# A transformer trunk in fp32r: lines of the moving tensors 540 floats apart in place of 576, and a pad before the weights

## What was changed

The lines of the four moving tensors stand 540 floats (2160 bytes) apart in place of 576 (2304 bytes). Still only the first 528 of a line are used. A tensor of 32 floats that nothing uses is put between act_l and raw. With it, everything from raw on starts 40 x 36 x 4 - 128 = 5632 bytes lower. No instruction is added, removed or reordered.

```diff
-    ROW = -(-L // 64) * 64
+    ROW = L + 12
...
         xl = sb("xl", [P, KD, ROW], F32R)[:, :, 0:L]
         act_h = sb("act_h", [P, PART[0], ROW], F32R)[:, :, 0:L]
         act_l = sb("act_l", [P, PART[0], ROW], F32R)[:, :, 0:L]
+        weight_pad = sb("weight_pad", [P, 32])
         raw = sb("raw", [P, 2, UNITW])
         wh = sb("wh", [P, 2, UNITW], F32R)
         wl = sb("wl", [P, 2, UNITW], F32R)
```

## The program it belongs to

```python
D_MODEL, D_FF, SEQ, N_META, DEPTH = 1024, 2816, 512, 16, 2

def swiglu(x, w_gate, w_up, w_down):
    return (jax.nn.silu(x @ w_gate) * (x @ w_up)) @ w_down

def reference(x, meta_tokens, ...):
    h = jnp.concatenate([meta, x], axis=1)
    for layer in range(DEPTH):
        last = layer == DEPTH - 1
        h = h + 0.5 * swiglu(rmsnorm(h, norm_ff1[layer]), ff1_w_gate[layer], ff1_w_up[layer], ff1_w_down[layer])
        hn = rmsnorm(h, norm_mix[layer])
        if layer % 2 == 0:
            mix = conv_ssm_mixer(hn, even_w_in[idx], ..., even_w_out[idx])
        else:
            mix = window_attention(hn, attn_w_qkv[idx], ..., attn_w_o[idx], real_queries_only=last)
        if last:
            h = h[:, N_META:]
        h = h + mix
        h = h + 0.5 * swiglu(rmsnorm(h, norm_ff2[layer]), ff2_w_gate[layer], ff2_w_up[layer], ff2_w_down[layer])
    return h
```

## Baseline

| | |
|---|---|
| time, median of 2 | 1881.63 us (1880.82 to 1882.45) |
| profiled execution: its own time, its span | 1882.0 us, 1880.0 us |
| TensorE matmul busy | 1865.3 us (99%), 13887 instructions |
| VectorE, ScalarE, GpSimd busy | 955.1, 599.6, 350.8 us |
| granted TensorE clock | 0.998 |
| DMA | 188.29 MB, mean 100 GB/s |

### One profiled run, no edit

One profiled execution on the slowest core, in us unless ns is written; L12 is line 12 of the kernel. 1 busy time (PEld: TensorE's weight loads), 2 busy tenths in 40 slices (PEclk: granted clock), 3 DMA queues, 4 the chain that ended last, 5 costly groups with the idle time before them and its releaser, 6 DMA issues.

```text
span 1880.0 us, 33855 instructions
## 1 busy us (share of the span) xinstructions
PE 1865.3 (99%) x13887; PEld 1765.6 (94%) x13887; DVE 955.1 (51%) x1077; ACT 599.6 (32%) x707; POOL 350.8 (19%) x629
## 2 busy tenths in 40 slices
PE   8999999999999999999999999999999999999999
PEld 8999999999999999999999999999988788888887
DVE  5444356568765443344564443445556654434443
ACT  5222222332243222222342222223456442222232
POOL 2888889414330000000000000000012000000000
PEclk9999999999999999999999999999999999999999
DMA  7332444547523332433243323322321233333423
GB/s 183 90 84 84 142 147 128 163 126 185 137 69 90 90 84 84 120 82 83 70 126 90 84 84 101 90 81 71 112 73 46 62 96 92 92 94 104 110 70 87
DMA packets 330785, 188.29 MB, mean 100 GB/s; under 512 B 8152, under 2 KB 323832, under 8 KB 330712
## 3 DMA queue, kind: packets, MB, share of 16 engines
q1 hardware_dynamic: 323296, 166.81, 32.0%
q0 software_dynamic: 7088, 20.38, 4.0%
q10 hardware_dynamic: 328, 0.07, 0.0%
HBM read 174.91 MB, written 11.14 MB: 99 GB/s over the span
## 4 chain that ended last, share of the span: by engine, by line
PE 95%; DVE 2%; issue 1%; ACT 1%; DMA 1%; ACTq 0%; POOL 0%; SPq 0%; DVEq 0%
PE ps L799 78%; PE ps L1015 5%; PE ps L1057 2%; PE ps L1126 2%; PE ps L1076 1%; PE ps L1265 1%; PE ps L1227 1%; DMA raw<-in_ff_w_down 1%; PE ps L844 1%; PE ps L1167 0%; PE ps L976 0%; PE ps L975 0%; PE ps L966 0%; DVE r L1592 0%; DVE wl L1563 0%
## 5 line engine op out<-in xcount | busy, mean ns | idle before, releaser
L799 PE MATMUL ps<-xh,wh 128*128 128x264 f32 (+1 forms) x2432 | 557.7, 299 | 0.3 <-DVE t_a L1616 0.2
L799 PE MATMUL ps<-xh,wl 128*128 128x264 f32 (+1 forms) x2432 | 556.6, 298 | 0.0
L799 PE MATMUL ps<-xl,wh 128*128 128x264 f32 (+1 forms) x2432 | 556.6, 298 | 0.0
L1563 DVE TENSOR_TENSOR wl<-raw,wh 128x2048 fp32r<-128x2048 f32 x171 | 398.3, 2329 | 173.6 <-ACT wh L1276 173.6
L1276 ACT ACTIVATE wh<-raw 128x2048 fp32r<-128x2048 f32 x172 | 327.5, 1904 | 248.6 <-PE ps L799 205.7
L799 PEld LDWEIGHTS ps<-xh,wh 128*128 128x128 f32 x2432 | 384.9, 188 | 15.3 <-issue 1.4
L799 PEld LDWEIGHTS ps<-xl,wh 128*128 128x128 f32 x2432 | 384.8, 188 | 13.8 <-issue 0.2
L799 PEld LDWEIGHTS ps<-xh,wl 128*128 128x128 f32 x2432 | 384.8, 188 | 13.8
L799 PE MATMUL ps<-act_h,wh 128*128 128x264 f32 (+1 forms) x1232 | 282.2, 298 | 1.2 <-DVE wl L1563 1.2
L799 PE MATMUL ps<-act_h,wl 128*128 128x264 f32 (+1 forms) x1232 | 281.6, 298 | 0.0
L799 PE MATMUL ps<-act_l,wh 128*128 128x264 f32 (+1 forms) x1232 | 281.5, 298 | 0.0
(11 more groups left out here) (308 smaller groups left out, 1681.3 us busy)
## 6 DMA issues: line engine op xcount, KB each, us to landing
raw<-in_ff_w_gate SPq DMA_DIRECT2D x88, 512.0 KB, 4.0
raw<-in_ff_w_up SPq DMA_DIRECT2D x87, 512.0 KB, 5.2
raw<-in_ff_w_down SPq DMA_DIRECT2D x64, 384.0 KB, 4.0
raw<-in_ff_w_down SPq DMA_DIRECT2D x64, 320.0 KB, 3.7
raw<-in_even_w_in SPq DMA_DIRECT2D x16, 512.0 KB, 5.3
raw<-in_attn_w_qkv SPq DMA_DIRECT2D x12, 512.0 KB, 4.4
raw<-in_even_w_out SPq DMA_DIRECT2D x8, 512.0 KB, 4.5
raw<-in_attn_w_o SPq DMA_DIRECT2D x8, 512.0 KB, 4.6
```

The source lines that it names most:

```text
L799: last = nc.tensor.matmul(ps[:, 2 * pair + hf, 0:nh], w[:, slot, b * P:(b + 1) * P], x[:, k0 + k, c0 + hf * nh:c0 + (hf + 1) * nh], start= ...
L1563: v.tensor_tensor(wl[:, c % 2, :], raw[:, c % 2, :], wh[:, c % 2, :].bitcast(F32), ALU.subtract).then_inc(wl_ready, 1)
```

## Expected

The prediction took TensorE to bound the kernel almost everywhere, with only matmul spacing open to change. It summed no terms: no real change was likeliest, 1878 us, range 1822 to 1912, between a 58 us gain (1824) and a 44 us loss (1926).

## On the chip

Run time went up by 1.2%.

| | before | after |
|---|---|---|
| time, median | 1881.63 us (2 runs) | 1904.15 us (1903.34 to 1904.96, 2 runs) |
| ratio, 95% interval | | 1.0118 (1.0093 to 1.0142) |
| span of the profiled execution | 1880.0 us | 1902.9 us |
| granted TensorE clock | 0.998 | 0.998 |
| instructions | 33855 | 33855 |

A forecast was written before the change was run, and what follows sets the result against it.

The forecast's parts named there:

- TensorE bounds the kernel: Almost everywhere, through one matmul helper in long unbroken pieces; only the 120 and 227 ns per matmul could move.
- The 116 us above the column time: Helper's 9408 short and 1584 long matmuls: about 94 + 22 us above column time, the most better placing could give.
- a fixed cost of swapping weights: Matmul helper: the excess over column time comes from swapping weights, not placing, so new addresses leave it alone.
- the spacing of 0.24 us a pair: Kernel before: matmul pairs kept 0.24 us at many distances from their weights, taken as evidence for a fixed cost.
- the forecast of no real change: Whole kernel: likeliest 1878 us; within 2% given 0.56.
- breaking up the pattern: Matmul helper: if half the excess is a conflict that 2160-byte lines break up, 58 us go, 1824 us; one in four.
- The way to slower: Odd 16-byte starts or new weight clashes cost 4 ns on each of 10992 matmuls: 44 us, 1926 us; over 2% slower 0.18.

## Afterwards

### Why the prediction was wrong

The main cause: TensorE's matmuls run at a spacing that depends on where the moving lines lie against the weights, and the change took both out of the fastest placing of all that were run. Call distance the address of a weight block less that of the line it multiplies, modulo 256 bytes. The kernel before had it at 0 for every line and block (224 for the second half of a short line, which is read 1056 bytes on). Lines of 2160 bytes against weight blocks of 512 spread it over steps of 16 bytes. A matmul of 264 columns went from 120.0 to 121.5 ns and one of 512 from 226.7 to 231.5 ns. In the shared matmul helper that is 9408 x 1.5 = 14 us and 1584 x 4.8 = 8 us. Read from the chains, the four FFNs lost 19.5 us (their matmuls lost about 1.2 more, but a wait for weights of that length is gone) and the two mixers 4.0 us, and the start was 0.6 us shorter; that makes the 22.9 us of span. That the distance is one cause is shown by shifts that leave both strides as they were. With all lines as before, moving the weights by 128 bytes made the kernel 1919.6 us and moving them by 256 bytes left it at 1881.8 us. With every moving line 16 bytes further in, the kernel took 1907.2 us; with the weights moved by the same 16 bytes too, 1886.4 us. That is not the whole cause of the change's loss. With lines of 2160 bytes, each line put at distance 0 to its own block by spacing the weights out, the kernel still took 1907.6 us, short matmuls 121.1 ns (122.7 in up tiles, which stood at 128) and long ones 232.3 ns.

Point by point:

- **TensorE bounds the kernel, and the change adds no instruction and no wait, so only the rate of the matmuls can move the time.** Right. Before and after have 33855 instructions, a granted clock of 0.998, which is the 2.4 GHz level, and no wait over 3.6 us on TensorE. VectorE's busy time moved by 0.8 us and ScalarE's by 0.1 us, beside the chain. The loss is spread over all stages: 9.3 us in the two middle FFNs (6336 short matmuls), 7.0 us in the last one (1584 long ones).
- **The 116 us above the column time are a fixed cost of swapping weights, since the spacing of 0.24 us a pair did not vary with place, and new addresses leave it alone.** This step failed, and the forecast of no real change with it. The evidence was a sample with almost no variation in it: the many distances of the kernel before are only two modulo 256 bytes, 0 and 224. The prediction said that only two occur and still gave 0.56 to a time within 2% of before and 0.26 to a gain. The spacing has a part that depends on place: it went from 120.0 to 121.5 ns and from 226.7 to 231.5 ns with the change, and 120.0 ns is the best value that any of ten placings gave; the worst gave 123.3.
- **If placing matters, breaking up the pattern gains up to 58 us.** Wrong in sign. It was assumed that a constant distance might be a constant conflict. At distance 0 it is the reverse: the shift of 128 bytes cost 38.7 us, of 16 bytes 26 us, and no kernel with several distances came under 1904 us. The 10 ns above the 110 ns of columns stay where they are in the best case; no run here took any of it away.
- **The way to slower: 4 ns on each of 10992 matmuls, 1926 us.** Right in kind, as it named new clashes with the weights beside odd starts, and too large for short matmuls by a factor of 2.7: 1.5 ns on each short one and 4.8 ns on each long one. The other half of it, that starts at odd multiples of 16 bytes cost, holds for long matmuls only: with distances kept and all lines and weights 16 bytes in, short ones stayed at 120.0 ns and long ones went from 226.7 to 230.0. The time of 1904.15 us lay inside the range of 1822 to 1912, but that is the width of the range and not its mechanism: most of the chance inside it stood for no change, and the interval of the ratio, 1.0093 to 1.0142, leaves 1 out.

The Trainium skill, "SBUF — State Buffer", section "SBUF: two separate sides", says that on the engine side only the port pair shared by VectorE and GpSimd causes contention and that TensorE never waits on anyone. The traces do not contradict this for other engines: before the change every gate and up tile of the second and third FFN but the first two takes 5760 ns, whatever VectorE, ScalarE and the DMA do. But a reader who takes it to mean that addresses do not matter to TensorE is corrected by the 38.7 us of 128 bytes.

The Trainium skill, "TensorE: Matmul & The Clock Gate", section "Back-to-back issue gap", gives columns / 2.4 + 2.5 ns for a single matmul's gap at the full clock; an estimate by that page is 112.5 ns for 264 columns and 215.8 ns for 512. This stream, with a weight load for each matmul, shows 120.0 and 226.7 ns at best, and the measurement decides.

What stays open. First, the mechanism. The weight loads run while the matmul before them streams (in the trace a load starts every 0.12 us, as the matmuls do), so that a clash of the two reads would fit; no counter shows it, and the runs show only the dependence on the distance. Second, the part that does not hang on a line's own weights. With lines of 528 floats and the weight blocks spaced so that each distance is 0 modulo 256, short matmuls took 121.4 ns and the kernel 1903.0 us; packed weights gave 122.4 ns and 1913.1 us. Long matmuls took 231.7 ns in both, so for them nothing shows that a distance of 0 helps once the lines are off steps of 256 bytes. One candidate is the change of block, where the next block's weights are read while the last matmul of this one streams, 64 bytes modulo 256 beyond the start of its line; another is the step of the lines or of the weight blocks itself. The runs did not separate them, for a step off 256 bytes brings all of these together, and the steps within a block do not point at one place. Third, for the same reason, the shares of single distances in the 1.5 ns of the change are not told apart. Fourth, the addresses do not fix the spacing alone. With all weights moved by 128 bytes, short matmuls took 123.3 ns in the first and second FFN and 122.2 ns in the third; with all moving lines 16 bytes in, 122.2 ns in the first and 121.7 ns in the second and third. The second and third FFN read the same tensors at the same addresses in the same order; the first differs only in which of the two weight buffers, 8192 bytes apart, comes first. What picks one of the two rates is open; at the placing of before, and with the weights moved by 256 bytes, all three FFNs stay at 120.0 ns.

### What to carry to other kernels

Where a kernel is one long stream of matmuls, place is a parameter. The fastest placing here had the stride of the moving lines and the stride of the weight blocks each at a multiple of 256 bytes (2304 and 512), and the difference of their bases too. Equal remainders of the two strides are not enough: 2112 with 576 bytes took 1903.0 us and 2160 with 624 bytes (up tiles at 128) 1907.6 us, against 1881.6. Look again whenever a tensor is added or resized in between, since 128 bytes cost this kernel 2%. A rate that is the same everywhere in a trace does not show that it depends on nothing; ask first which variable stood still. The spacing of starts shows such a loss, where the busy share (99% in both) and the waits do not.

### What the runs showed of the hardware that was not expected

- A shift of the weights by 128 bytes against the moving tensors took the matmuls of 264 columns from 120.0 to 123.3 ns (122.2 in the third FFN) and those of 512 from 226.7 to 232.4 ns; a shift by 256 bytes changed neither.
- At distances other than 0 the time of a block is uneven but repeats: in the second FFN, with lines 576 floats apart, with a period of two blocks (738 and 742 ns with the shift of 128, 728 and 732 with that of 16), with lines of 540 over a gate or up tile, in both weight buffers.
- The same addresses can run at two rates within one execution: 3168 matmuls in 390.83 us (123.4 ns each) and then 3120 in 381.52 us (122.3 ns) with the shift of 128.
- The 16 bytes by which lines and weights were both shifted cost the short matmuls nothing and the long ones 3.3 ns each.
